# Expert casts in small pieces away from the cross-attention, and the last quarter's first products made early and kept in DRAM

**Trace summary.** How to read it: one execution, slowest core, us unless ns; L and a number is a source line. 1 busy time by engine, 2 the same in 40 slices (tenths; PEclk the granted TensorE clock), 3 DMA queues, 4 the chain that set the end, 5 groups by cost and what they waited for, 6 DMA issues and landing times.

```text
span 3592.1 us, 53209 instructions; the slowest of 8 cores (3569.0 to 3592.1 us)
## 1 busy us (share of the span) xinstructions
PE 2886.9 (80%) x15310; PEld 1397.4 (39%) x15600; DVE 2270.1 (63%) x6400; ACT 1379.8 (38%) x2383; POOL 78.7 (2%) x151
## 2 busy tenths in 40 slices
PE   3968777675546532379999999999999999999999
PEld 1433333332223210244445544445544445544444
DVE  3333777778223359977779847779757789633333
ACT  1315677776223321342225532325433225431112
POOL 0000000000000000000000000000000000000000
PEclk7988888887778875569999999999999999999999
DMA  8763999892889540144456765556774458665553
GB/s 159 129 135 77 117 118 124 119 123 82 119 173 136 115 151 1 71 166 159 164 175 223 256 237 176 171 176 222 253 242 159 152 169 279 245 230 186 198 200 124
DMA packets 189320, 584.57 MB, mean 163 GB/s; under 512 B 26736, under 2 KB 98672, under 8 KB 177648
## 3 DMA queue, kind: packets, MB, share of 16 engines
q1 hardware_dynamic: 166448, 383.92, 32.3%
q0 software_dynamic: 22592, 197.24, 29.1%
HBM read 591.71 MB, written 165.68 MB: 211 GB/s over the span
## 4 chain that ended last, share of the span: by engine, by line
PE 62%; DVE 14%; DMA 10%; issue 8%; ACT 4%; another core or an unknown queue 2%; DVEq 1%; ACTq 0%; SPq 0%; POOL 0%; POOLq 0%
PE ps_pO L198 22%; PE ps_pA L198 21%; PE ps_bpr L198 4%; PE ps_apr L198 4%; DMA hh_d<-sb_chT 3%; PE ps_pX L198 2%; PE ps_pX L1501 2%; DVE sb_eq L1728 1%; DMA sb_cxt<-xown 1%; DMA sb_xT<-xTo 1%; DMA sb_xT<-xTp 1%; PE ps_cpO L198 1%; DVE sb_eq L1725 1%; DVE sb_rig L1758 1%
## 5 line engine op out<-in xcount | busy, mean ns | idle before, releaser
L198 PE MATMUL ps_pO<-sb_vt,sb_gw 128*128 128x512 bf16 x3992 | 966.3, 382 | 32.1 <-DVE sb_gw L1811 14.8
L198 PE MATMUL ps_pA<-sb_hf,sb_ut 128*128 128x512 bf16 x4008 | 964.0, 381 | 7.1 <-ACT sb_ge L1583 2.2
L1583 ACT ACTIVATE sb_ge<-ps_pA 128x512 bf16<-128x512 f32 x512 | 305.7, 597 | 1178.0 <-PE ps_pA L198 1100.9
L198 PEld LDWEIGHTS ps_pO<-sb_vt,sb_gw 128*128 128x128 bf16 x4096 | 397.2, 98 | 493.2 <-issue 42.6
L198 PEld LDWEIGHTS ps_pA<-sb_hf,sb_ut 128*128 128x128 bf16 x4096 | 398.4, 98 | 468.7 <-issue 13.2
L1794 DVE TENSOR_TENSOR sb_acc<-ps_pO,sb_acc 128x512 f32<-128x512 f32 x512 | 354.1, 692 | 280.7 <-PE ps_pO L198 260.0
L1811 DVE TENSOR_TENSOR sb_gw<-sb_ge,sb_wsl 128x512 bf16<-128x512 bf16 x512 | 216.7, 423 | 347.0 <-ACT sb_ge L1583 301.0
L1574 ACT ACTIVATE sb_Wst<-ps_pX 128x512 bf16<-128x512 f32 x512 | 274.1, 597 | 119.5 <-PE ps_pX L1501 119.5
L1501 PE MATMUL ps_pX<-sb_rig,sb_ohj 128*128 128x128 bf16 x2048 | 181.5, 241 | 48.0 <-DVE sb_rig L1761 47.6
L1501 PEld LDWEIGHTS ps_pX<-sb_rig,sb_ohj 128*128 128x128 bf16 x2048 | 151.5, 108 | 108.1 <-issue 62.8
L1758 DVE TENSOR_TENSOR sb_rig<-sb_iota,sb_sl 128x2048 bf16<-128x2048 bf16 x128 | 157.4, 1229 | 1.6 <-ACT sb_sl L1562 1.6
(11 more groups left out here) (227 smaller groups left out, 3308.0 us busy)
## 6 DMA issues: line engine op xcount, KB each, us to landing
sb_ut<-ub SPq DMA_DIRECT2D x256, 512.0 KB, 4.6
sb_vt<-vb SPq DMA_DIRECT2D x64, 2048.0 KB, 9.9
wd_d<-sb_Wst POOLq DMA_DIRECT2D x32, 2048.0 KB, 8.9
sb_wsl<-wd_d SPq DMA_DIRECT2D x64, 1024.0 KB, 8.5
ub<-uT POOLq DMA_DIRECT2D x16, 2048.0 KB, 30.6
vb<-ev POOLq DMA_DIRECT2D x16, 2048.0 KB, 30.5
sb_xT<-xTp POOLq DMA_DIRECT2D x12, 1024.0 KB, 13.1
sb_cxt<-xown SPq DMA_DIRECT2D x16, 512.0 KB, 6.3
```

The lines of the kernel that those rows point to most:

```text
L198: m = pe.matmul(out_ap, lhsT=l, rhs=r, start=(i == 0), stop=(i == n - 1))
L1583: act.activation(out=ge[n % 2][:], in_=pA[n % 3][:], func=AF.Gelu_apprx_tanh).then_inc(S["ge"], 1)
```

**Timings so far.**

| what | value |
|---|---|
| time, median of 3 | 3603.54 us (3600.32 to 3855.66) |
| the profiled execution: span, slowest core | 3592.1 us (cores 3569.0 to 3592.1), granted TensorE clock 0.893 |
| PE / DVE / ACT busy | 2886.9 us (80%) / 2270.1 (63%) / 1379.8 (38%) |
| `pA` matmuls | 964.0 us, mean 381 ns |
| `pO` matmuls | 966.3 us, mean 382 ns |
| GeLU, ACT, x512 | 305.7 us, mean 597 ns |
| multiplication with W, DVE, x512 | 216.7 us, mean 423 ns |
| addition to `acc`, DVE, x512 | 354.1 us, mean 692 ns |
| hardware queues / software queue | 383.92 MB, 32.3% / 197.24 MB, 29.1% of 16 engines |

**Task.**

```
x = x + mixer(rmsnorm(x))                       # stages a and bc
x = x + cross_attention(rmsnorm(x), mem)        # stage c, 4 heads, 256 memory tokens
h = rmsnorm(x)
sc = (h @ w_query) . sub_keys                   # 8 heads x 2 x 128 keys
v1,i1 = top16(sc[0]); v2,i2 = top16(sc[1]); top_s, idx = top16 of v1[:,None] + v2[None,:]
W[position, idx] = softmax(top_s)               # 16 of each of 8 heads
x = x + (W * gelu(h @ expert_u.T)) @ expert_v   # 16384 experts
y = rmsnorm(x)
```

**Modification.** The casts become 128 pieces of 128 rows. 80 are issued during the mixer, spread over each block by waits on its products, none during the cross-attention, 16 during the first selection and 32 in the first 96 slots; the loads of the second table wait for the pieces that they read. The first products of the last quarter, with their GeLU, are made in the first selection (77 in the 77 steps from the seventh on, 51 in the 29 steps from step 84), written to `gw` and stored to `pre_d` in 16 blocks of 1 MB. For that the first table is read once more in the first selection and not in the last quarter. There, `hf`, free by then, takes those blocks, one for 8 slots, on the software queue, and VectorE multiplies from `hf`. The other lines of the diff join semaphores.

```
+        def cast_piece(q):
+            name = "castu" if q < 64 or (q >= 96 and q % 8 < 4) else "castv"
+            src, dst, j = (uT_d, ub_d, q) if q < 64 else (ev_d, vb_d, q - 64)
+            pool.dma_start(out=dst[j * 128:(j + 1) * 128, :], in_=src[j * 128:(j + 1) * 128, :]).then_inc(S[name], 16)
...
@@ pool_bc
-                        for _ in range(1 + b % 2):
-                            if done < 20:
-                                cast_rows(done)
-                                done += 1
+                        for j in range(4):
+                            if j:
+                                pool.wait_ge(S["P"], 4 * (b - 1) + j)
+                            for _ in range(2 - j % 2):
+                                if done < 80:
+                                    cast_piece(done)
+                                    done += 1
@@ stage_c
-                def pool_c():
-                    for t in range(12):
-                        if t >= 1:
-                            pool.wait_ge(S["cS"], t)
-                        cast_rows(20 + t)
@@ stage_def
+            NU = (NG - 1) * NS
+            pre_at = [[] for _ in range(NS)]
+            for m in range(NS):
+                pre_at[SEL0 + m if m < 77 else 84 + (m - 77) * 29 // 51].append(m)
...
                     for s in range(NS):
                         step(0, s, 0)
+                        for m in pre_at[s]:
+                            pre(m)
                         step(0, s, 1)
@@ sp_f
+                    def store_p(R):
+                        sp.wait_ge(S["ge"], 8 * R + 8)
+                        sp.dma_start(out=pre_d[R], in_=gw[R % 2][:].rearrange("p i t -> p (i t)")).then_inc(S["pp%d" % (R % 2)], 16)
...
+                    for m in range(NS):
+                        if m % 2 == 0:
+                            load_u(3 + m // 2)
+                        if m % 8 == 7:
+                            store_p(m // 8)
@@ pool_f
+                    def load_p(R):
+                        if R == NU // 8:
+                            pool.wait_ge(S["pp0"], 128)
+                            pool.wait_ge(S["pp1"], 128)
+                            pool.wait_ge(S["scp"], 16 * NG)
+                        elif R == NU // 8 + 1:
+                            pool.wait_ge(S["up"], NS + NU)
+                        else:
+                            pool.wait_ge(S["gw"], 8 * (R - 1))
+                        pool.dma_start(out=hf[(R + 1) % 2][:].rearrange("p i t -> p (i t)"), in_=pre_d[R % 16]).then_inc(S["hf%d" % ((R + 1) % 2)], 16)
...
                     for s in range(NS):
+                        for m in pre_at[s]:
+                            if m % 8 == 0:
+                                pool.wait_ge(S["up"], m + 1)
+                                cast_piece(80 + m // 8)
...
                     for n in range(N + 14):
+                        if n < 96 and n % 3 == 0:
+                            if n % 12 == 0:
+                                late_cast(pool, 6 + n // 12)
+                            pool.wait_ge(S["up"], NS + n + 1)
+                            cast_piece(96 + n // 3)
@@ pe_f
+                    def pre(m):
+                        c, a = divmod(m, 2)
+                        if m == 0:
+                            pe.wait_ge(S["hf1"], 16)
+                        if a == 0:
+                            pe.wait_ge(S["ut%d" % (c % 3)], 16 * (c // 3 + 1))
+                        if m >= 3:
+                            pe.wait_ge(S["ge"], m - 2)
+                        mm_group(pA[m % 3][:], [(ut[c % 3][:, a, kc, :], hf[1][:, kc, :]) for kc in range(8)]).then_inc(S["up"], 1)
@@ act_f
+                    def pre(m):
+                        R, i = divmod(m, 8)
+                        act.wait_ge(S["up"], m + 1)
+                        if R >= 2 and i == 0:
+                            act.wait_ge(S["pp%d" % (R % 2)], 16 * (R // 2))
+                        act.activation(out=gw[R % 2][:, i, :], in_=pA[m % 3][:], func=AF.Gelu_apprx_tanh).then_inc(S["ge"], 1)
@@ dve_f
-                            dve.wait_ge(S["ge"], n + 1)
+                                if n >= NU:
+                                    dve.wait_ge(S["hf%d" % ((R + 1) % 2)], 16 * ((R - NU // 8) // 2 + 3 + (R + 1) % 2))
+                            if n < NU:
+                                dve.wait_ge(S["ge"], NS + n + 1)
+                            src = ge[n % 2][:] if n < NU else hf[(R + 1) % 2][:, i, :]
```

More of the change, by code:

```diff
@@ L105, in build @@
     wd_d = dt_own("wd_d", [2 * NTILE, 128, 128 * 64], BF16)
+    pre_d = dt_own("pre_d", [16, 128, 8 * 512], BF16)
     es = ExitStack()
@@ L109, in build @@
         S = Sems(nc, es, """C G P SS a2 aSS aa ab_in add aea aed agst ah apj arb arl asq axT bE bO bS bT bTa bTd bY bYe bnm bnr bri byb bys c1e c2e
-            c3e cE cL cO cPn cS cT1 cT2 cT3 cX cast0 cast1 chs0 chs1 cin0 cin1 cin2 cin3 cin4 cin5 cnm cr1 cr2 cri cst0
-            cst1 cst2 cst3 cst4 cst5 cst_in cx1 cx2 cx_s2 cxs dg dn ev fch fo gF_in gbd_in gd ge gfin_in gt0 gt1 gw gxe
+            c3e cE cL cO cPn cS cT1 cT2 cT3 cX castu castv chs0 chs1 cin0 cin1 cin2 cin3 cin4 cin5 cnm cr1 cr2 cri cst0
+            cst1 cst2 cst3 cst4 cst5 cst_in cx1 cx2 cx_s2 cxs dg dn ev fch fo gF_in gd ge gt0 gt1 gw gxe
             hf0 hf1 hm_in hs io_in kq_in kstst mch mm_in mn mw0 mw1 oPN oh org orn osqa oya oyan pw rb rbl rep scf scn
             scp scv setup sk_in sl slT slc sq sqx tail tg tix tk u1 u3 up ut0 ut1 ut2 vt0 vt1 wA_in wAg wS_in w_G w_K
-            w_Q w_V wd0 wd1 wl0 wl1 wo_in wqp0 wqp1 wsst wst xT0 xT1 xc xl0 yx0 yx1 yx2 yx3""")
+            w_Q w_V wd0 wd1 wl0 wl1 wo_in wqp0 wqp1 wsst wst xT0 xT1 xc xl0 yx0 yx1 yx2 yx3
+            pp0 pp1""")
         base = (nc.sbuf_base + 31) // 32 * 32
@@ L199, in mm_group, with late_cast @@
             return m
-        def cast_rows(k):
-            src, dst, j = (uT_d, ub_d, k // 2) if k % 2 == 0 else (ev_d, vb_d, k // 2)
-            pool.dma_start(out=dst[j * 512:(j + 1) * 512, :], in_=src[j * 512:(j + 1) * 512, :]).then_inc(S["cast%d" % (k % 2)], 16)
+        def cast_piece(q):
+            name = "castu" if q < 64 or (q >= 96 and q % 8 < 4) else "castv"
+            src, dst, j = (uT_d, ub_d, q) if q < 64 else (ev_d, vb_d, q - 64)
+            pool.dma_start(out=dst[j * 128:(j + 1) * 128, :], in_=src[j * 128:(j + 1) * 128, :]).then_inc(S[name], 16)
+        def late_cast(eng, R):
+            name, base = ("castu", 1024) if R % 2 == 0 else ("castv", 512)
+            eng.wait_ge(S[name], base + 64 * (R // 2 - 3))
         def stage_a():
@@ L257, in sp_a @@
                     sp.wait_ge(S["ah"], 8)
-                    sp.dma_start(out=gbf[:], in_=gbd_d[:, :, :]).then_inc(S["gbd_in"], 16)
+                    sp.dma_start(out=gbf[:], in_=gbd_d[:, :, :]).then_inc(S["wA_in"], 16)
                     sp.dma_start(out=wAf[:], in_=w_in_d[:, 0, :, :]).then_inc(S["wA_in"], 16)
@@ L458, in act_a @@
                             root_x(1)
-                            act.wait_ge(S["wA_in"], 16)
+                            act.wait_ge(S["wA_in"], 32)
                             for kc in range(8):
@@ L531, in dve_a @@
                             squares(1)
-                            dve.wait_ge(S["gbd_in"], 16)
+                            dve.wait_ge(S["wA_in"], 32)
                             dve.tensor_copy(out=gbd[:], in_=gbf[:]).then_inc(S["dg"], 1)
@@ L1298, in stage_c @@
                 sp_c()
-                pool_c()
                 pe_c()
@@ L1382, in stage_def, with run @@
                 pX = ps_n(pc, "pX", [128, 512], F32, 3)
-                def run(step, slot):
+                def run(step, slot, pre):
                     for s in range(NS):
                         step(0, s, 0)
+                        for m in pre_at[s]:
+                            pre(m)
                         step(0, s, 1)
@@ L1413, in load_v @@
                             sp.wait_ge(S["dn"], 8 * (R - 1))
+                        if R == 0:
+                            late_cast(sp, 7)
+                        if 8 <= R < 16:
+                            late_cast(sp, R)
                         sp.dma_start(out=vt[R % 2][:], in_=vb_v[R % 16]).then_inc(S["vt%d" % (R % 2)], 16)
-                    sp.dma_start(out=gfin[:], in_=gfin_d[:, :]).then_inc(S["gfin_in"], 16)
-                    sp.wait_ge(S["cast0"], 256)
-                    sp.wait_ge(S["cast1"], 256)
+                    sp.wait_ge(S["castu"], 1024)
                     for c in range(3):
                         load_u(c)
+                    for m in range(NS):
[3 more added lines that the diff above has]
+                            store_p(m // 8)
                     load_v(0)
@@ L1424, in sp_f @@
                     for n in range(N):
-                        if n % 2 == 0 and 3 + n // 2 < N // 2:
-                            load_u(3 + n // 2)
+                        if n % 2 == 0 and 3 + n // 2 < NU // 2:
```

(56 more changed lines are left out.)

**Forecast.** Cross-attention was taken as bound by DMA, the first selection by VectorE, the last quarter by TensorE. Sum: 3604 - 105 - 20 - 220 + 40 + 15 = 3314 us, 8 times in 10 between 3230 and 3420.

**After the run.** The kernel now needs 7.1% less time.

The changed kernel is faster: 0.929 of the time before, with a 95% interval of 0.9255 to 0.9329. That is 3348.9 and 3354.1 us against 3600.3 and 3603.5 us. In two of its four runs one die ran at a lower clock, so their median, 3463 us, lies outside the predicted range, and all that follows compares the other runs.

A forecast was written before the change was run, and what follows sets the result against it.

The forecast's parts named there:

- cross-attention: Cross-attention stage: it waits for DMA beside the casts; without casts about 270 us, so 105 us off.
- quarter 1: First slots: 32 cast pieces on DMA engines already busy for 0.52 of the time, plus 15 us.
- mixer: Mixer: same bytes of casts, but small pieces shorten some waits of its block loads, an estimated 20 us off.
- first selection: First selection: becomes bound by TensorE in its second half, 51 products in 29 steps, plus 40 us, with the clock rising.
- last quarter: Last quarter: bound by TensorE, half of it first products; 240 us could go, less DMA waits, so 220 us saved.
- 30 us were added to fill the stage: Cross-attention: some 30 us to fill it, on top of about 240 us for 16 tiles and two draining steps.
- half of a 483 us window: Last quarter: TensorE busy 481 of 483 us, half of it first products, so 240 us could go.
- 20 us of waits for loads: Last quarter: DMA waits of about 20 us in all, as each block's loads must come at 280 GB/s.
- The strongest way to slower: Half clock in first selection, late casts, DMA-bound last quarter, no cross-attention gain: about 3870 us; chance of slower 0.02.

**Why the prediction was right or wrong.**

The forecast was 3314 us; the kernel took 3349 and 3354 us, 37 us more. The direction and most of the size were as forecast, and the two main mechanisms were right. Two terms came out better than predicted, by 30 and 6 us (cross-attention, quarter 1), three worse, by 20, 42 and 24 us (mixer, first selection, last quarter): 50 us short on the median core, whose span fell by 241 us; the timed runs fell by 250. The step that failed most is the price of the first selection: the forecast took the extra work of TensorE there, at about its true size, and put the traffic beside it and the tail behind it at nothing.

**The main cause.** Two stretches with idle engines were put to use. In the cross-attention, TensorE, VectorE and ScalarE waited for DMA while the expert tables were cast beside it: without casts it takes 234 instead of 369 us. And 128 products of 1.73 us, half of TensorE's work in the last quarter, moved into a selection in which TensorE was busy 101 of 279 us: the last two quarters take 196 us less together, the selection and its tail 82 us more. Each part was run alone: the casts moved alone took about 3503 us where the kernel before took 3606, the early products alone 3436 us. The two gains make 273 us, the change brought 250.

**Cross-attention, predicted 105 us off: 135 us.** The mechanism was right. The pace of 13.4 us a tile was read correctly from late tiles, but 30 us were added to fill the stage. They do not exist: the stage took 234 us, less than 18 such tiles, and the input tiles and weights landed in time once no cast stood beside them (the loads of `wS` landed after a median of 20 us instead of 97). That casts in quarter-size pieces would have done as well is ruled out: with 48 small pieces beside it the stage took 349 us.

**Mixer, predicted 20 us off: none** (907.8 and 907.7 us up to the cross-attention). The step that failed took DMA pieces in the chain of waits for waits. The chain named four block loads of 21 to 22 us, but the engines' idle time says how long anything really waited for them. Before, from 300 to 900 us (who waited for the `xT` loads: us in total, times):

```profile
  DVE sb_sqx L886: 3.5, 4
```

3.5 us in all could be won. The smaller pieces did shorten these loads (the slowest landed after 15.4 us instead of 22.0, and nothing waited for them any more), and the time stayed. The chain goes from an instruction to the load that it needed, however long that load had been under way beside other work.

**First selection, predicted 40 us more: 82 us with its tail.** It was said that it becomes bound by TensorE in its second half and that the clock rises under denser work. Both came out. Up to the one-hots TensorE was busy 169 of 184 us at a granted clock of 0.96, where it had been busy 40 of 174 at 0.59; in the one-hot steps 126 of 161 at 0.94, where it had been busy 60 of 105, in short bursts, at 0.50, its lower level of 1.2 GHz. The Trainium skill, TensorE: Matmul & The Clock Gate, section "Why this matters for your kernels", asks for TensorE to be kept busy continuously to get its full throughput; the trace agrees, with these four clocks.

The price has three parts, and only the first was in the forecast. First, TensorE's own work: a one-hot step with one product takes 3.44 us, as good as the 3.41 before, one with two takes 5.17; the 22 steps with two make 39 us, and the part stayed at 145 us against 105.6 both with the casts taken out and with the table loads taken out, and TensorE waited for no DMA in it in either kernel. The 40 us that the forecast gave for 51 products in 29 steps, without a working, have this size. Second, traffic, put at nothing: table loads, stores of the products and cast pieces together put the DMA engines at 0.82 of the time in the one-hot steps, TensorE waited 8 to 16 us, by core, for table loads, and it cost 16 us there and 7 us ahead of it; with either casts or table loads removed, these vanished. Third, the tail, put at nothing too: it takes 40 instead of 20 us with the DMA engines at 0.97, as W took 15.7 us to be stored and 14.1 to be read back, where it had taken 6.5 and 5.9. With the casts moved elsewhere the tail was 31.5 us. The division of the last 11 us between table loads, first loads of the slots and stores was not tried.

**Quarter 1, predicted 15 us more: 9 us.** With the late casts issued beside the cross-attention instead it is 501.0 us, as before, so the 32 pieces cost 9 us.

**Last quarter, predicted 220 us off: 189, and 196 with quarter 3.** The step that failed is its size: half of a 483 us window, 240 us, was taken for first products. That window held the end of quarter 3. Between its own bounds the quarter took 450 us, and the work to remove was 128 x 1.73 = 221 us. On top, 20 us of waits for loads were forecast; the loss against 221 us is 25 us, but it has another cause, and that the two sizes are close is luck. Those loads did not matter: leaving out 14 of 16 MB of stored products shortened the quarter by 7 us and the kernel by nothing that can be measured. 17 us were the handover, in which the third quarter's output is stored and the residual then loaded into the same `acc`, one behind the other, while TensorE stands still for up to 10.6 us. With both left out the quarter fell from 261 to 238 us, and quarters 3 and 4 together by 17. What the other 8 us are stays open. Before, with slots twice as long, TensorE was busy 447 us of the quarter's 450, the same pair of DMAs included.

The Trainium skill, Perfetto Trace Analysis, section "Optimization Strategy", says that where the most-contended engine changes over time, interleaving the regimes can help. The runs agree: early products alone bring 0.953.

**The strongest way to slower** needed half clock in the selection and a last quarter bound by DMA. Neither came: the clock was 0.96 and 0.94 in the two parts that hold the products, and TensorE was busy 239 of 261 us in the last quarter.

**What to carry to other kernels.**

Work that a later stage is bound by can be made in an earlier stage where its engine is idle, and paid for with a store and a load; size the gain with the stage's own bounds, and the price with what still fits into one step of the earlier stage. Here one product of 1.73 us in a one-hot step cost next to nothing, and the second lengthened the step by as much as it took itself. Price the transfers that come with the work too: here they cost as much again (23 us beside the work and 20 us behind it, against 40). Before taking a DMA in the chain of waits for something to win, look up how long an engine was idle for it. When a stage's time halves, look again at everything that was hidden under its old length, above all a store followed by a load into the same buffer.

**What the runs showed of the hardware.**

A casting DMA from DRAM to DRAM (float32 to bfloat16) held the DMA engines much longer per byte than the other traffic of the same stage. In the cross-attention before, the software queue carried nothing but twelve casts of 512 rows (a row is 2,048 wide, two experts), the hardware queues everything else (core 6, 911 to 1286 us; packets, MB, share of 16 engines):

```profile
q0 software_dynamic: 960, 25.17, 54.7%
q1 hardware_dynamic: 20331, 25.36, 23.0%
```

That is 205 us of all 16 engines for 25 MB, counted as written, 123 GB/s; the rest went at 294 GB/s, and at 312 once the casts were gone. How much of this is the conversion, and how much that such a DMA reads twice the bytes that it writes and has DRAM at both ends, no run separates. The Trainium skill, DMA: Bandwidth & Descriptors, section "Rules for kernel authors", says that DMAs issued from different engines share the same 16 DMA engines; the trace agrees, since with casts on GpSimd's queue a 256 KB store on SyncE's took up to 46.6 us to land, and without them 4.0 at most.

Small cast pieces were little slower on the engines. With 48 pieces of 128 rows beside the cross-attention (core 0, 908 to 1264 us):

```profile
q0 software_dynamic: 1536, 25.17, 61.0%
```

That is 217 us for the same bytes, against 205.

Two kinds of traffic of which TensorE's one-hot steps bore either alone cost 16 us together: 145.5 us with table loads and no casts, 145.1 with casts and no table loads, 161.1 with both.

A stop of 10.6 us at the head of the last quarter went with a lower granted clock in it: 0.95 to 0.97 on three cores, against 0.98 to 1.00 on the same cores with the store and reload left out, and 1.00 before.
